# Gate evacuation behind the weight split in the input-projection windows of a hybrid decoder layer

## The diff under test

On ScalarE the gate copy of window w-1 moves from ahead of the high-part copy of window w+3 to behind it. On VectorE the low-part subtraction of window w+3 moves from behind the gate add of window w-1 and the two modulation units to ahead of them. The operations are the same.

```diff
@@ -480,12 +480,12 @@
             for w in range(W_HEAD):
-                if 0 < w < W_LOW:
-                    gate_out(w - 1)
                 split_hi(w + 3)
                 if w == W_LOW:
                     act.wait_ge(used, w + 1)
                     act.activation(galow_x[0:RANK, :], ps[0:RANK, 7, TOK:], ACT.Copy).then_inc(low_x, 1)
+                elif w and w < W_LOW:
+                    gate_out(w - 1)
                 if w < W_LOW and w % 8 == 6 and w // 8 < 3:
                     h_part(w // 8 + 1)
@@ -820,13 +820,13 @@
                     dve.tensor_tensor(galow[0:RANK, :], ps[0:RANK, 7, 0:TOK], galow_x[0:RANK, :], ALU.add).then_inc(low_ready, 1)
+                split_lo(w + 3)
                 if 0 < w < W_LOW:
                     gate_out(w - 1)
                 for _k in range(2):
                     if next_unit < 4 * KT:
                         head_unit(next_unit)
                         next_unit += 1
-                split_lo(w + 3)
                 if q < 3 and s == 6:
                     shift_and_scale(q + 1)
                     h_scale(q + 1)
```

## The program it belongs to

```python
mod = jax.nn.silu(c) @ w_ada[l] + b_ada[l]
sh1, sc1, gt1, sh2, sc2, gt2 = (m[:, None, :] for m in jnp.split(mod, N_MOD, axis=-1))
h = rmsnorm(x, g_pre_mix[l]) * (1.0 + sc1) + sh1
# in token_mixer:
proj = h @ w_in
gq, gk, gv, gr, ga_low, mq, mk, mv, gate_a, gate_b = jnp.split(proj, offs, axis=-1)
...
merged = jax.nn.sigmoid(gate_a) * y_a + jax.nn.sigmoid(gate_b) * y_b
```

## Baseline

| | |
|---|---|
| time, median of 3 runs | 1508.44 us (1506.37 to 1511.78) |
| time of the profiled execution | 1508.44 us |
| its span in the profile | 1506.6 us |
| TensorE (PE) busy | 1440.2 us, 96% of the span |
| VectorE (DVE) busy | 1108.0 us, 74% |
| ScalarE (ACT) busy | 754.0 us, 50% |
| granted TensorE clock, mean | 0.989 |
| share of TensorE in the chain that ended last | 82% |

### Its profile

How to read it: one execution, slowest core, us unless ns; L and a number is a source line. 1 busy time by engine, 2 the same in 40 slices (tenths; PEclk the granted TensorE clock), 3 DMA queues, 4 the chain that set the end, 5 groups by cost and what they waited for, 6 DMA issues and landing times.

```text
span 1506.6 us, 19960 instructions
## 1 busy us (share of the span) xinstructions
PE 1440.2 (96%) x7386; PEld 1230.2 (82%) x7386; DVE 1108.0 (74%) x1117; ACT 754.0 (50%) x745; POOL 85.0 (6%) x176
## 2 busy tenths in 40 slices
PE   1899999999999999999889999999999999999997
PEld 1777888888888888778778888888888888888886
DVE  6888978888898987865587777777777666455544
ACT  3453443354535455424466666666665665444443
POOL 3000001110101000000000000000000000000000
PEclk9899999999999999999999999999999999999999
DMA  9999979798979877866547677577675555555553
GB/s 362 356 357 348 315 228 319 241 315 263 298 253 303 277 251 250 287 225 245 181 152 237 226 248 237 183 250 237 225 238 192 183 185 192 195 195 195 195 194 112
DMA packets 235526, 367.03 MB, mean 244 GB/s; under 512 B 11455, under 2 KB 161473, under 8 KB 234706
## 3 DMA queue, kind: packets, MB, share of 16 engines
q1 hardware_dynamic: 215536, 294.69, 59.1%
q0 software_dynamic: 18848, 69.23, 13.0%
q10 hardware_dynamic: 1090, 2.40, 0.4%
HBM read 364.18 MB, written 2.10 MB: 243 GB/s over the span
## 4 chain that ended last, share of the span: by engine, by line
PE 82%; DVE 7%; DMA 6%; ACT 2%; issue 2%; POOL 1%; SPq 0%; DVEq 0%; POOLq 0%
PE ps L1150 82%; DMA ada<-in_w_ada 3%; DVE lo L699 1%; DMA raw<-in_w_in 1%; DVE acc_a L728 1%; DVE acc L709 1%; ACT hi L426 1%; DMA raw<-in_w_gla_out 1%; DMA raw<-in_w_moba_out 0%; DMA raw<-in_w_up 0%; DVE acc_b L728 0%; POOL maskf L380 0%; POOL maskf L382 0%; DVE yo L1022 0%; DVE yt L1022 0%
## 5 line engine op out<-in xcount | busy, mean ns | idle before, releaser
L1150 PE MATMUL ps<-hT,hi 128*128 128x512 f32 x1936 | 468.0, 394 | 2.8 <-DVE hT L1062 2.4
L1150 PEld LDWEIGHTS ps<-hT,hi 128*128 128x128 f32 x1936 | 357.3, 189 | 75.3 <-issue 3.0
L426 ACT ACTIVATE hi<-raw 128x2048 fp32r<-128x2048 f32 x117 | 223.9, 1915 | 290.3 <-DMA raw<-in_w_in 190.2
L699 DVE TENSOR_TENSOR lo<-raw,hi 128x2048 fp32r<-128x2048 f32 x117 | 267.4, 2286 | 73.6 <-ACT hi L426 73.2
L1150 PEld LDWEIGHTS ps<-hT,lo 128*128 128x128 f32 x1936 | 248.2, 191 | 9.4
L1150 PE MATMUL ps<-hT,lo 128*128 128x256 f32 x1936 | 251.1, 283 | 0.0
L1111 DVE TENSOR_TENSOR lo<-raw,hi 128x2048 fp32r<-128x2048 f32 x88 | 200.1, 2291 | 51.0 <-ACT hi L660 50.9
L1150 PE MATMUL ps<-hi,hT 128*128 128x512 f32 x768 | 185.9, 395 | 7.6 <-DVE hT L755 7.6
L1150 PEld LDWEIGHTS ps<-hi,hT 128*128 128x128 f32 x768 | 143.4, 189 | 38.2 <-issue 8.5
L1150 PE MATMUL ps<-hi,asp 128*128 128x512 f32 x704 | 173.9, 389 | 0.0
L660 ACT ACTIVATE hi<-raw 128x2048 fp32r<-128x2048 f32 x88 | 166.2, 1906 | 5.4 <-DMA raw<-in_w_up 4.4
(11 more groups left out here) (196 smaller groups left out, 1336.0 us busy)
## 6 DMA issues: line engine op xcount, KB each, us to landing
raw<-in_w_up SPq DMA_DIRECT2D x176, 512.0 KB, 4.4
raw<-in_w_in SPq DMA_DIRECT2D x162, 512.0 KB, 5.3
ada<-in_w_ada POOLq DMA_DIRECT2D x128, 512.0 KB, 4.9
raw<-in_w_down SPq DMA_DIRECT2D x88, 512.0 KB, 4.2
adar<-in_w_ada SPq DMA_DIRECT2D x64, 512.0 KB, 7.8
raw<-in_w_o SPq DMA_DIRECT2D x32, 512.0 KB, 4.8
raw<-in_w_gla_out SPq DMA_DIRECT2D x16, 512.0 KB, 5.1
raw<-in_w_moba_out SPq DMA_DIRECT2D x16, 512.0 KB, 5.2
```

Of the source, the lines that this page charges most:

```text
L426: act.activation(hi[:, w % 4, :], raw[:, w % 4, :], ACT.Copy).then_inc(hi_done, 1)
L699: dve.tensor_tensor(lo[:, w % 4, :], raw[:, w % 4, :], hi[:, w % 4, :].bitcast(F32), ALU.subtract).then_inc(lo_done, 1)
L1150: return pe.matmul(out_, lhsT, rhs, start=start, stop=stop)
```

## On the chip

Change in run time: +1.3%.

The kernel takes 1526.47 us, the median of 4 runs (1524.55 to 1534.81), against 1507.4 us for the kernel before, measured beside it in 4 runs. The ratio is 1.0127, 95% interval 1.0101 to 1.0153: about 19 us slower. The profiled execution has a span of 1526.2 us (1506.6 before).

What follows compares the result with a forecast made beforehand. The prediction took DMA and TensorE to be close to joint limits in the gate-projection stage; 4.1 + 2 + 0.5 = 6.6 us of delays, less one microsecond for the queue's slack, gave 1514 us, range 1508.5 to 1518.5.

Steps and rivals of the forecast that it cites:

- New activations would wait behind two units at the end of the first two quarters: Gate-projection stage, first two quarters: modulation stands behind two units, 2.6 us, plus 1.5 us for a partly repaid second delay: 4.1 us.
- Column sums would wait for late units in the third quarter alone: After the seventh window, units end at 13.3 us against 11 us; hidden in the first two quarters, about 2 us in the third.
- Gate adds would be 0.9 us late, and earlier fetches would take most of that away: Gate adds end at 11.9 us where TensorE wants the bank at 11 us; earlier fetches remove most, leaving 0.5 us.
- The clock: TensorE's clock behind its stops: the prediction had no term for it.
- ScalarE's copies gain nothing: ScalarE's eight gate copies move by a window, inside their slack, so they gain nothing.
- The prediction's rival: DMA queue alone sets the stage, TensorE stalls only shorten the next fetch: about 1509.5 us; chance of within 0.3%: 0.38.
- A fetch queue starved by late units: Rival set up for the experiments, not in the prediction: late units hold their slots and starve the fetch; no chance given.

## Afterwards

### Why the prediction was wrong: the waits came out too small, and the clock behind them was left out

**The main cause.** The change put two things that were ready (two modulation units, a gate add) on VectorE behind a subtraction that must first wait for a weight fetch and ScalarE's copy. VectorE works in order: its first unit started at 86.77 us, as the subtraction begun at 84.56 us ended, and TensorE stood waiting for that unit and the next. Its time standing ahead of the subtractions grew from 8.0 to 22.1 us. The Trainium skill says in "TensorE: Matmul & The Clock Gate", section "Architectural detail: the array is 16× 32×32, not 1× 128×128", that the queues of ScalarE and VectorE are strictly first in, first out. The trace agrees: the units started in order behind the waiting subtraction. TensorE stopped at three column sums and ahead of five windows, 7.8 + 4.9 us in the trace, while 3.8 us of earlier waits fell away; behind some of the stops it ran at half clock (granted clock 0.50 from 89.5 to 96.4 us), which made column sums and windows 11.2 us longer. These make 20.1 of the 21.5 us that the stage lost, and the time rose from 1507.4 to 1526.47 us.

**The forecast was slower, 1514 us, range 1508.5 to 1518.5: the direction was right, the size not.** The measured loss of 19 us is more than three times the forecast. In order of the prediction's steps:

- *New activations would wait behind two units at the end of the first two quarters: 4.1 us.* In the changed kernel this shows nowhere: the late column sums made TensorE itself so late that it waited for no new activations after those of the first quarter. The units do delay the activations once the sums are nearly on time: with only the last two units of each quarter ahead of the subtraction, the wait for activations at the end of the first quarter grew from 1.42 to 3.82 us (2.05 us of units stood on that path, and its fetch was 1.1 us longer); at the second it was 1.20 us against 2.10 before. The prediction had the two the wrong way round: it let the sums hide behind the activations.
- *Column sums would wait for late units in the third quarter alone: 2 us.* The path was right: 13.3 us were forecast from the end of a window to the last unit, and the chain shows 14.0 (75.47 to 89.49 us); 0.4 us of the difference is the issue of the fetch, which the forecast left out. But TensorE stood for 3.3 us of that, and it stopped in all three quarters: 3.3, 1.3 and 3.2 us. This term was mis-sized: it measured 7.8 us, while 3.8 us of waits for activations vanished.
- *Gate adds would be 0.9 us late, and earlier fetches would take most of that away: 0.5 us in all.* It was 4.9 us, at five windows. The fetches hardly landed earlier: on the chain they took 6.70, 6.88, 6.23 and 6.29 us, against 6.50 and 7.19 before. And at the last three of these windows an earlier fetch could not help: VectorE was busy for 27.47 of the 28 us from 168 to 196 us, in rounds of 5.92 us against 5.44 us for a window of TensorE, a loss of 0.48 us each time. Before, it had the same work but was further ahead. With the units put back ahead and only the gate adds late, the kernel was 0.37% slower (0.14% to 0.59%), 5.6 us.
- *The clock: not in the sum at all.* This is the largest single term, 11.2 us in the trace. An experiment on the late units alone shows a part of it. With the gate adds back ahead and the units late, the kernel was 1.01% slower (0.69% to 1.34%); the same kernel with spare matmuls in the three waits, so that TensorE hardly stood, was 0.50% slower (0.34% to 0.65%). The units came as late; what changed is that TensorE kept working, and so, but for one window, its clock. So some 7.7 us of about 15 there were half clock, an estimate from two intervals that just fail to meet. With fewer spare matmuls, which left TensorE idle for 0.67 and 0.95 us ahead of the second and third sums, the clock fell there and the time shows no gain: 1.04% slower (0.52% to 1.55%). The Trainium skill, "TensorE: Matmul & The Clock Gate", section "What's actually happening", says that "the default state is throttled, and activity releases the throttle". The trace agrees: at the first stop the same column sums took 3.57 us against 1.84, a factor of 1.94, at a granted clock of 0.50 against 1.00.
- *ScalarE's copies gain nothing.* Right: with ScalarE's order changed alone the ratio was 0.998 (0.9953 to 1.0007).

**Rivals.** The prediction's rival was that the DMA queue alone sets this stage and gives every stop back; instead the DMA engines stood empty from 95.8 to 101.6 us, and the time rose. A fetch queue starved by late units, as the whole cause, would have come back to before with the units back in place; it came to 1.0037 with an interval above 1. Against it as a part speak the traces: in the changed kernel the fetches on the chain took 6.23 to 6.88 us, no more than the 6.50 and 7.19 us before, the DMA share was 0.99 again from 102 to 130 us, and between 36 and 235 us no trace shows TensorE waiting for a fetch or its high-part copy for more than 0.8 us. The lower DMA share follows the stops, as the empty stretch lies behind the first one.

**What stays open.** How the clock's share divides in the changed kernel was tested by time only on the variant with late units; spare matmuls in the changed kernel itself gave 1.0077 (1.0051 to 1.0103) against 1.0127 (1.0101 to 1.0153), the right way but with intervals that touch. The kernels with and without spare matmuls behind the 7.7 us ran on different chips, each against the kernel before on its own. Why the clock fell behind some stops and not behind others of the same length is open. The first window of the stage took 5.23 to 6.73 us in its high part over the kernels, 5.82 to 6.56 us in three with the same order there; its 1.6 us are not explained.

### What to carry to other kernels

On an in-order engine, whatever is ready and awaited by TensorE belongs ahead of an operation that must wait for a fetch; moving a wait-bound operation forward turns its wait into everybody's. Ask also whether the engine can catch up afterwards: with rounds of 5.92 us against windows of 5.44 us, VectorE could not. When a change makes a busy TensorE stop, price the stop twice: its length, and the matmuls behind it at half clock, which here cost about as much again (11.2 us beside 12.7 us of stops), though not behind every stop. And when two new delays can hide one another, follow which of them TensorE meets first.

### What the runs showed of the hardware that was not expected

- With spare matmuls in the wait ahead of the 16 one-column sums, 0.21, 0.49, 0.67 and 0.95 us of remaining idle time were still followed by a high part of 5.50, 5.52, 5.46 and 6.50 us; without idle time, or once with 0.17 us, it took 3.89 to 3.93 us. Without spare matmuls, 0.48 us of idle time ahead of the sums was followed by 3.92 us, at a granted clock of 1.00. So a short remaining pause did not settle it alone.
- Stops of like length ahead of a window ended either way: 2.12 and 1.26 us were followed by 3.96 us at a granted clock of 1.00 (units ahead, gate adds late), but 1.90 us in the changed kernel by 5.54 us, and 1.92 and 1.28 us, with only the last units of a quarter ahead, by 5.53 and 5.47 us, at 0.68 to 0.69. The runs do not show what tells them apart.
- A lower DMA share over a stretch did not make a fetch quicker. From 95 to 130 us the engines were busy for 79% of the time after and 99% before, and a 512 KB half of a weight fetch took a median of 5.6 and 5.4 us: the 79% are an empty stretch of some 6 us and then 0.99, not thinner traffic. From 190 to 225 us, beside 2 and 4 other fetches of that size instead of 11 and 12, it took 4.1 and 4.5 us.
